# Down products one expert later, and expert weights in 4 MB units, in a float32 mixture-of-experts encoder layer

**Trace summary.** One profiled execution on the slowest core, in us unless ns is written; L12 is line 12 of the kernel. 1 busy time (PEld: TensorE's weight loads), 2 busy tenths in 40 slices (PEclk: granted clock), 3 DMA queues, 4 the chain that ended last, 5 costly groups with the idle time before them and its releaser, 6 DMA issues.

```text
span 1045.6 us, 12367 instructions
## 1 busy us (share of the span) xinstructions
PE 986.5 (94%) x4651; PEld 431.8 (41%) x4651; DVE 193.7 (19%) x485; ACT 129.8 (12%) x288; POOL 101.9 (10%) x185
## 2 busy tenths in 40 slices
PE   7999999999989899898989899898989899899997
PEld 4765534343434344243434333343434343243432
DVE  1351412121212111021212111021212111021212
ACT  1162111111101110001110110001110110011111
POOL 0100101010101001010101001010101001010000
PEclk9999999999989999999999999999999999899999
DMA  8892699999999999999999999999999999899994
GB/s 302 337 385 81 248 422 429 428 426 429 429 427 429 429 429 427 429 429 429 426 430 428 428 428 430 429 427 429 429 430 426 429 429 429 334 430 429 427 426 173
DMA packets 33630, 418.05 MB, mean 400 GB/s; under 512 B 4308, under 2 KB 5992, under 8 KB 8912
## 3 DMA queue, kind: packets, MB, share of 16 engines
q1 hardware_dynamic: 33616, 417.86, 94.7%
HBM read 416.78 MB, written 1.06 MB: 400 GB/s over the span
## 4 chain that ended last, share of the span: by engine, by line
PE 72%; DMA 26%; DVE 0%; SPq 0%; ACT 0%; issue 0%; DVEq 0%
PE bank L1067 28%; DMA dn<-in_w_down_dram 26%; PE bank L1102 20%; PE bank L1040 6%; PE bank L1079 4%; PE bank L943 3%; PE bank L1091 3%; PE bank L849 2%; PE bank L875 1%; PE bank L850 1%; PE bank L929 1%; PE bank L915 1%; PE bank L1111 0%; PE bank L1016 0%; PE bank L835 0%; PE bank L886 0%
## 5 line engine op out<-in xcount | busy, mean ns | idle before, releaser
L1067 PE MATMUL bank<-gu,xe 128*64 128x512 f32 x2048 | 446.6, 593 | 0.0
L1102 PE MATMUL bank<-dn,ae 128*64 128x512 f32 x1024 | 247.6, 635 | 43.4 <-DMA dn<-in_w_down_dram 42.3
L1067 PEld LDWEIGHTS bank<-gu,xe 128*64 128x64 f32 x2048 | 159.0, 137 | 281.8 <-issue 281.8
L757 DVE TENSOR_TENSOR guf<-bank,b_gu 128x512 f32<-128x512 f32 x64 | 44.0, 688 | 720.2 <-PE bank L1091 720.2
L1102 PEld LDWEIGHTS bank<-dn,ae 128*64 128x64 f32 x1024 | 76.6, 145 | 192.4 <-issue 154.3
L404 ACT ACTIVATE gu_sb<-bank 128x512 f32<-128x512 f32 x64 | 38.2, 597 | 413.6 <-PE bank L1067 413.6
L360 POOL COPY pick_now<-picks 128x4 f32 (+2 forms) x47 | 9.1, 193 | 788.7 <-PE bank L1111 778.6
L1079 PE MATMUL bank<-y_sb,scatter 64*128 64x512 f32 x256 | 72.0, 640 | 0.7 <-ACT y_sb L404 0.7
L1040 PEld LDWEIGHTS bank<-hot,x_sb 128*128 128x128 f32 x512 | 61.6, 196 | 11.8 <-issue 11.6
L1040 PE MATMUL bank<-hot,x_sb 128*128 128x128 f32 x512 | 64.5, 284 | 0.0
L1091 PEld LDWEIGHTS bank<-const,gu_sb 128*128 128x128 f32 x256 | 35.7, 209 | 49.7 <-ACT gu_sb L404 25.4
(11 more groups left out here) (136 smaller groups left out, 319.5 us busy)
## 6 DMA issues: line engine op xcount, KB each, us to landing
gu<-in_w_gate_up_dram SPq DMA_DIRECT2D x128, 2048.0 KB, 28.0
dn<-in_w_down_dram SPq DMA_DIRECT2D x64, 2048.0 KB, 24.1
w_in_sb<-in_w_in_dram SPq DMA_DIRECT2D x8, 640.0 KB, 10.2
w_out_sb<-in_w_out_dram SPq DMA_DIRECT2D x1, 4096.0 KB, 15.9
toep<-bias_rows_dram SPq DMA_DIRECT2D x1, 1536.0 KB, 8.0
const<-in_consts_dram SPq DMA_DIRECT2D x1, 1152.0 KB, 10.9
x_sb<-in_x_dram SPq DMA_DIRECT2D x2, 512.0 KB, 3.8
out_dram<-out_sb SPq DMA_DIRECT2D x4, 256.0 KB, 2.5
```

Source lines behind the costliest of these rows:

```text
L757: nc.vector.tensor_tensor(guf[:, :].rearrange("p (j c s) -> p j c s", j=2, c=4), T, bias, ALU.add).then_inc(turned_read, 1)
L1067: ins = mm(bank[n // 2][SLOTS * (n % 2):SLOTS * (n % 2 + 1), :].rearrange("q (m c) -> q m c", c=4), xe[:, 2 * k + r, p, :], by_part[:, r, ...
L1102: ins = mm(bank[3][SLOTS * n:SLOTS * (n + 1), :], ae[:, u, r % 2, r // 2, :], dn[u][:, r * D + n * HALF:r * D + (n + 1) * HALF], start=u = ...
```

**Timings so far.**

| what | value |
| --- | --- |
| device time, median of 3 (lowest to highest) | 1047.54 us (1047.29 to 1049.29) |
| the profiled execution: its own time | 1047.68 us |
| the profiled execution: its span | 1045.6 us |
| TensorE matmuls busy | 986.5 us, 94% of the span |
| VectorE, ScalarE, GpSimd busy | 193.7, 129.8, 101.9 us |
| granted TensorE clock, mean | 0.978 of full speed |
| read from HBM | 416.78 MB, 400 GB/s over the span |
| packets of all transfers | 33,630 |
| chain that ended last | PE 72%, DMA 26% |
| a 2 MB unit, issue to landing, median | 28.0 us (`gu`), 24.1 us (`dn`) |

**Task.**

```python
def moe_ffn(h, w_router, b_router, w_gate_up, b_gate_up, w_down, b_down):
    logits = (h @ w_router) + b_router                  # h: (256, 1024), logits: (256, 32)
    top_vals, top_idx = lax.top_k(logits, 4)
    gates = jax.nn.softmax(top_vals, axis=-1)
    ...
    def expert_block(args):
        tok, e = args
        xb = h_pad[tok]
        gu = xb @ w_gate_up[e] + b_gate_up[e]           # (1024, 2048)
        g = jnp.minimum(gu[:, ::2], SWIGLU_LIMIT)
        up = jnp.clip(gu[:, 1::2], -SWIGLU_LIMIT, SWIGLU_LIMIT)
        act = g * jax.nn.sigmoid(g * SWIGLU_ALPHA) * (up + 1.0)
        return act @ w_down[e] + b_down[e]              # (1024, 1024)
    ...
    # the rows, times their gates, are added to their tokens
x = x + moe_ffn(rmsnorm(x, norm2), ...)
```

**Change tried.** The units of expert weights have 4 MB in 128 rows of 32 KB: four slots for `w_gate_up`, one for `w_down`, the same bytes of SBUF in all. TensorE does the down products of expert n-1 behind the gate and up products of expert n, then the gates of n, the pick of the next pair, and the scatter of n-1. The queue's order follows: `w_down` of n behind `w_gate_up` of n+2, other orders for the last experts, and the last `w_down` comes in two halves of 2 MB that go to free `w_gate_up` slots. Ahead of the loop, the second expert's `w_gate_up` is loaded in two units where it was four, the first at the same place as before, the second where the last was; the load in between is gone. The gate and up products read groups of four columns at a stride of 16 elements, where it was 8. Smaller tensors (`norm2`, the router's weights, the biases) are laid out so that their rows match the new order. The core of the diff:

```diff
-UNIT = 4 * DE
-GU_UNITS, DN_UNITS = KD // 2, 2
+UNIT = 8 * DE
+GU_UNITS, DN_UNITS = KD // 4, 1
 HALF = 512
 SLOTS2 = 2 * SLOTS
 GU_RING = 2 * GU_UNITS
+LAST_DN = 2
...
-    gu = [sb(f"gu{q}", [UNIT], F32, 16 * q) for q in range(GU_RING)]
-    dn = [sb(f"dn{q}", [UNIT], F32, 128 + 16 * q) for q in range(DN_UNITS)]
-    b_gu_rows = sb("b_gu_rows", [DE], F32, 60)
+    gu = [sb(f"gu{q}", [UNIT], F32, 32 * q) for q in range(GU_RING)]
+    dn = [sb(f"dn{q}", [UNIT], F32, 128 + 32 * q) for q in range(DN_UNITS)]
...
-    w_gu_v = w_gate_up[0].rearrange("e (k p r) n -> e k p (r n)", p=P, r=2)
-    w_dn_v = w_down[0].rearrange("e (u p r) n -> e u p (r n)", p=P, r=4)
+    w_gu_v = w_gate_up[0].rearrange("e (k p r) n -> e k p (r n)", p=P, r=4)
+    w_dn_v = w_down[0].rearrange("e (u p r) n -> e u p (r n)", p=P, r=8)
...
-        for k in range(2):
-            load_gu(sp, 1, k, GU_UNITS + k)
+        load_gu(sp, 1, 0, GU_UNITS)
         sp.wait_ge(s["four_ps"], NT)
         sp.dma_start(b_down_sb[0:E, :], b_down[0]).then_inc(late_in, 16)
 
-        sp.wait_ge(s["pv_ps"], 2)
-        load_gu(sp, 1, 2, GU_UNITS + 2)
         sp.wait_ge(s["proj_ps"], 2 * NT)
         for u in range(DN_UNITS):
             load_dn(sp, 0, u)
         sp.wait_ge(s["logit_ps"], NT)
         load_gu(sp, 1, GU_UNITS - 1, GU_RING - 1)
...
-        def next_gu(g, p):
-            for k in range(GU_UNITS):
-                sp.wait_ge(gu_used, 2 * GU_UNITS * g + (GU_UNITS * p + k + 1))
-                load_gu(sp, (2 * g + (p + 2)) % E, k, GU_UNITS * p + k)
-
-        def next_dn(g, p):
+        def next_gu(g, n, units=range(GU_UNITS)):
+
+            for k in units:
+                sp.wait_ge(gu_used, 2 * GU_UNITS * g + (GU_UNITS * n + k + 1))
+                load_gu(sp, (2 * g + (n + 2)) % E, k, GU_UNITS * (n % 2) + k)
+
+        def next_dn(g, n):
+
             for u in range(DN_UNITS):
-                sp.wait_ge(dn_used, 2 * DN_UNITS * g + (DN_UNITS * p + u + 1))
-                load_dn(sp, (2 * g + (p + 1)) % E, u)
+                sp.wait_ge(dn_used, 2 * DN_UNITS * g + (DN_UNITS * (n - 1) + u + 1))
+                load_dn(sp, (2 * g + n) % E, u)
 
         sp.wait_ge(s["trips_ready"], 1)
-        pairs_less_1 = load_count(sp, 0)
         pairs_less_3 = load_count(sp, 1)
+        next_gu(0, 0)
+        next_gu(0, 1)
+        next_dn(0, 1)
         with sp.Fori(0, pairs_less_3) as g:
-            for p in range(2):
-                next_gu(g, p)
-                next_dn(g, p)
-        with sp.Fori(pairs_less_3, pairs_less_1) as g:
-            for p in range(2):
-                next_dn(g, p)
-                next_gu(g, p)
-        next_dn(pairs_less_1, 0)
+            for n in range(2, 4):
+                next_gu(g, n)
+                next_dn(g, n)
+        next_gu(pairs_less_3, 2, range(1))
+        next_dn(pairs_less_3, 2)
+        next_gu(pairs_less_3, 2, range(1, GU_UNITS))
+        next_dn(pairs_less_3, 3)
+        next_gu(pairs_less_3, 3)
+        next_dn(pairs_less_3, 4)
+        for q in range(LAST_DN):
+            sp.wait_ge(gu_used, 2 * GU_UNITS * pairs_less_3 + (4 * GU_UNITS + q + 1))
+            sp.dma_start(gu[q][:, 0:4 * D], w_dn_v[E - 1, 0][:, q * 4 * D:(q + 1) * 4 * D]).then_inc(gu_in[q], 16)
...
+        def rows_out(g, n, units=DN_UNITS):
+
+            a.wait_ge(dn_used, 2 * DN_UNITS * g + (DN_UNITS * (n - 1) + units))
+            copy(y_sb[:, :], bank[3][:, :]).then_inc(y_copied, 1)
+
+        def iteration(g, n):
+
+            i = 2 * g + n
+            begun = n > 0
 
             a.wait_ge(gu_half, i + 1)
             if begun:
                 a.wait_ge(turned, 2 * i)
             copy(gu_sb[:, 0, :], bank[0][:, :]).then_inc(gu_copied, 1)
-            a.wait_ge(gu_used, 2 * GU_UNITS * g + GU_UNITS * (p + 1))
+            a.wait_ge(gu_used, 2 * GU_UNITS * g + GU_UNITS * (n + 1))
             copy(gu_sb[:, 1, :], bank[1][:, :]).then_inc(gu_copied, 1)
             for half in range(2):
                 a.wait_ge(gate_ready, 2 * i + (half + 1))
                 nc.scalar.activation(half_sig[:, half, :], gate_c[:, half, :], ACT.Tanh, scale=ALPHA / 2).then_inc(sig_ready, 1)
+            if begun:
+                rows_out(g, n)
             a.wait_ge(scat_ps, i + 1)
             if begun:
                 a.wait_ge(scattered, i)
             copy(scatter[:, :], bank[2][:, 0:SEQ]).then_inc(scat_sb, 1)
-            a.wait_ge(dn_used, 2 * DN_UNITS * g + DN_UNITS * (p + 1))
-            copy(y_sb[:, :], bank[3][:, :]).then_inc(y_copied, 1)
...
             for a in range(2):
                 inputs(i % E, a, 2 * i + a)
-                if a == 0 and (not isinstance(i, int) or i > 0):
-                    v.wait_ge(dn_used, 2 * DN_UNITS * g + DN_UNITS * p)
+            if n > 0:
+                v.wait_ge(dn_used, 2 * DN_UNITS * g + DN_UNITS * n)
+            for a in range(2):
                 outputs(a, 2 * i + a)
-            if p == 1 and more:
-                rows(g + 1)
+            if n % 2 == 1 and more:
+                rows(g + (n + 1) // 2)
...
-        def pick(banks=(3, 0)):
+        def pick(copied=None):
 
             for b in range(2):
+                if b and copied is not None:
+                    pe.wait_ge(y_copied, copied)
...
-        def gate_up(g, p, first):
-
-            i = 2 * g + p
-            if not isinstance(i, int) or i > 0:
+        def gate_up(g, n):
+
+            i = 2 * g + n
+            if n > 0:
                 pe.wait_ge(turned_read, 2 * i)
-            if p == 0:
-                pe.wait_ge(rows_copied, 1 if first else 2 * g + 2)
             for k in range(GU_UNITS):
-                if first and k == GU_UNITS // 2:
-                    pe.wait_ge(rows_copied, 2)
-                slot = GU_UNITS * p + k
-                pe.wait_ge(gu_in[slot], 16 * g + 16)
-                by_part = gu[slot][:, :].rearrange("q (r a m h c) -> q r a h m c", r=2, a=2, h=2, c=4)
-                for r in range(2):
-                    for n in range(4):
-                        ins = mm(bank[n // 2][SLOTS * (n % 2):SLOTS * (n % 2 + 1), :].rearrange("q (m c) -> q m c", c=4), xe[:, 2 * k + r, p, :],
-                                 by_part[:, r, n // 2, n % 2], start=k == 0 and r == 0, stop=k == GU_UNITS - 1 and r == 1)
-                        if k == GU_UNITS - 1 and r == 1 and n == 1:
+                if n % 2 == 0:
+                    pe.wait_ge(rows_copied, 2 * g + (n + k + 1))
+                slot = GU_UNITS * (n % 2) + k
+                pe.wait_ge(gu_in[slot], 16 * g + (16 * (n // 2) + 16))
+                by_part = gu[slot][:, :].rearrange("q (r m a h c) -> q r a h m c", r=4, a=2, h=2, c=4)
+                for r in range(4):
+                    for q in range(4):
+                        ins = mm(bank[q // 2][SLOTS * (q % 2):SLOTS * (q % 2 + 1), :].rearrange("q (m c) -> q m c", c=4), xe[:, 4 * k + r, n % 2, :],
+                                 by_part[:, r, q // 2, q % 2], start=k == 0 and r == 0, stop=k == GU_UNITS - 1 and r == 3)
+                        if k == GU_UNITS - 1 and r == 3 and q == 1:
                             ins.then_inc(gu_half, 1)
                 ins.then_inc(gu_used, 1)
 
...
-        def down(g, p):
-
-            i = 2 * g + p
-            for u in range(DN_UNITS):
-                pe.wait_ge(act_ready, 2 * i + (u + 1))
-                pe.wait_ge(dn_in[u], 16 * i + 16)
+        def down(g, n):
+
+            i = 2 * g + n
+            pe.wait_ge(dn_in[0], 16 * i)
+            for r in range(8):
+                if r % 4 == 0:
+                    pe.wait_ge(act_ready, 4 * g + (2 * n + r // 4 - 1))
+                for h in range(2):
+                    ins = mm(bank[3][SLOTS * h:SLOTS * (h + 1), :], ae[:, r // 4, r % 2, r // 2 % 2, :], dn[0][:, r * D + h * HALF:r * D + (h + 1) * HALF],
+                             start=r == 0, stop=r == 7)
+            ins.then_inc(dn_used, 1)
+
+        def last_down(g, n):
+
+            pe.wait_ge(act_ready, 4 * g + 2 * n)
+            for q in range(LAST_DN):
+                pe.wait_ge(gu_in[q], 16 * g + (16 * (n // 2) + 16))
                 for r in range(4):
-                    for n in range(2):
-                        ins = mm(bank[3][SLOTS * n:SLOTS * (n + 1), :], ae[:, u, r % 2, r // 2, :], dn[u][:, r * D + n * HALF:r * D + (n + 1) * HALF],
-                                 start=u == 0 and r == 0, stop=u == DN_UNITS - 1 and r == 3)
+                    for h in range(2):
+                        ins = mm(bank[3][SLOTS * h:SLOTS * (h + 1), :], ae[:, q, r % 2, r // 2, :], gu[q][:, r * D + h * HALF:r * D + (h + 1) * HALF],
+                                 start=q == 0 and r == 0, stop=q == LAST_DN - 1 and r == 3)
                 ins.then_inc(dn_used, 1)
 
         def gates_by_slot(i):
...
             ins.then_inc(scat_ps, 1)
 
-        def iteration(g, p, first=False, more=True):
-
-            i = 2 * g + p
-            gate_up(g, p, first)
-            if first:
+        def iteration(g, n, more=True):
+
```

(197 more changed lines are left out.)

6 lines of the change are left out of this document (3 added, 3 removed).

**Effect.** New time over old: 1.0168, so slower.

The changed kernel takes 1066.09 us (median of 4 runs, 1062.86 to 1068.82) against 1047.41 us before (median of 4): ratio 1.0168, interval 1.0127 to 1.0209. It is slower; 1037 us had been forecast. The profiled execution took 1062.86 us, its span is 1060.8 us, 15.2 us more than before. The four times lie in two pairs: 1062.86 and 1063.61 us at a mean granted clock of 0.998, 1068.57 and 1068.82 us at 0.993. The profile is one of the first pair.

The account below looks back on a forecast made before the run. It took the weight stream as the bound: last weights land at 1024 us, 15 us of work behind gives span 1039, half of 6 us off for longer rows gives span 1036, time 1038; it predicted 1037 us, range 1030 to 1043.

Parts of the forecast that it names:

- TensorE's work, taken as unchanged: Expert stage: TensorE's work per expert, 13.73 us gate and up, 7.04 us down, 4 to 6 us small, is below 29.4 us load.
- some 4 to 6 us of small ones: Expert stage, mid-kernel: TensorE's small products per expert, counted beside 13.73 us of gate and up and 7.04 us of down products.
- What counts is when the stream starts, how fast it runs and what follows its end: Expert stage: stream starts at 113 us, runs at 428 GB/s, last weights land at 1024 us, 15 us follow: span 1039 us.
- the stream's hole near 895 us: Near 895 us the stream before stood nearly idle, some 5.7 us; the new order should not have that hole.
- Moving the down products by one expert saves nothing in the steady state: Mid-kernel: DMA engines are never idle at 428 GB/s, so moved down products only meet their wait elsewhere; saving nothing.
- Longer rows may also run faster: Weight stream: 32 KB rows at 431 GB/s against 428 for 16 KB take off another 6 us, half of it counted.
- 2.1 MB less on chip at the start: Stream start at 113 us, as before, but with only 12.58 MB on chip, as the load in between is gone.
- The single 4 MB slot refills too late: Strongest way to slower, `w_down` slot: each expert waits 1 us with stream dry, 31 us more, 1069 us; slower had chance 0.06.

**Why the prediction was wrong.**

The kernel became slower by 1.68% (1066.09 against 1047.41 us), and the main cause, half of the loss or a little more, is a stride: with 4 MB units the pick, the matmuls that gather token rows for each pair of experts, loads its stationary operand (the one that TensorE takes in before each matmul) at a stride of 4 float32 elements instead of 2, and its weight loads go from 196 to 329 ns each. With this stride put back alone in the changed kernel it took 1055.72 us (ratio to before 1.0085), and with this stride alone put into the kernel before, that took 1058.17 us (ratio 1.0106). The next largest part is the lag of the down products: alone, with all units at 2 MB, it took 1052.10 us (ratio 1.0049). The two losses alone add up to 0.0155 of the 0.0168.

- TensorE's work, taken as unchanged: this was the step that failed worst. The forecast counted "some 4 to 6 us of small ones" per expert beside the large products, as before, and never asked what the new row layout does to operands other than the expert weights. It makes each pick 7.46 us instead of 3.96, and the 16 picks together 57 us longer. Only 10 to 11 us of that reach the end: in mid-kernel the pick fills TensorE's wait for `w_down` (42.3 us before, 13.3 after), and what counts is the first pick, which delays the first expert, and the last two, where TensorE no longer waits for loads. The Trainium skill, SBUF — State Buffer, under Door 1: The DMA port swizzle, says that accesses to SBUF keep full bandwidth while consecutive ones fall into the same 16-byte line, at least two to a line, and that each step to a new line costs. By that rule, a stride of 2 float32 elements still puts two into a line and a stride of 4 only one, and the runs agree: 196 against 329 ns. The same note puts the stride that is free for float32 at 4 elements; here the load was already slow at 4, and the measurement decides.
- "What counts is when the stream starts, how fast it runs and what follows its end": this frame failed too. It had the last weights land at 1024 us and the last down products start there; they landed at about 1040 us, as loads waited for slots for some 16 us in all between 950 and 1020 us, and even that was not what set the end. The last 150 us are bound by TensorE. Before, its last wait for a load ended at 891.8 us with 153.8 us of its work to come; after, at 917.4 us with 143.4 us. Reordering the last loads so that the stream had no gap until 1000 us and ended 9 us earlier changed nothing: 1065.19 us. The gain that was forecast from closing the stream's hole near 895 us, where the stream of the kernel before stood nearly idle (5.7 us), was not there to be had: TensorE waited for no load after 891.8 us.
- "Moving the down products by one expert saves nothing in the steady state": true, but it is not free at the end. `w_down` of an expert now comes behind 8.39 MB more of the stream, 19.6 us at 428 GB/s, while only the gate and up products and the turns of one expert, 15.3 us, have been taken from behind it; and behind the last wait TensorE now waits four times for a copy of 0.6 us ahead of a scatter, where it was once. That is some 6 us by this sum; with the lag alone and all units at 2 MB the kernel took 1052.10 us, ratio 1.0049 (1.0029 to 1.0070), 5 us more.
- "Longer rows may also run faster", 431 GB/s: right. 16 KB rows ran at 428 to 429 GB/s, 32 KB rows at 430 to 433. From 135 us to the last wait (782 us, 0.8% faster) this is worth some 6 us, and it is already within the measured loss. (The forecast's own sum came to 1038 us; its last line says 1037.)
- 2.1 MB less on chip at the start, which is 4.9 us at 428 GB/s: too small. What sets the start is when the first slot comes free. The stream ran out of slots at about 133 us and waited; the first slot now comes free after 4 MB of products (6.9 us) and not after 2 MB (3.5 us), and 3.6 us later because of the first pick: at 135.2 us instead of 128.2, 7.0 us later.
- "The single 4 MB slot refills too late", the way named to the other side with 1069 us: the time came near it, but by another road. Between 200 and 900 us the DMA engines were busy throughout at 430 to 433 GB/s; the slot did not run the stream dry.

What stays open: the changed kernel with the old stride (1.0085) and the lag alone (1.0049) differ by some 4 us, which would be the price of the larger units net of the faster stream. The code and the traces name two terms for it: the down products now wait for a whole `w_down` of 4 MB, where the first 2 MB were enough to begin (4.9 us of the stream at 428 GB/s), and the first slot comes free after 4 MB of products (3.4 us later); less the 6 us of the faster stream that is some 2 us, an estimate. With these terms the last wait should end 19.6 + 4.9 + 7.0 - 6 = 25.5 us later than before; it ended 25.6 us later. But the intervals of the two runs overlap (1.0056 to 1.0115, 1.0029 to 1.0070), and no run had large units without the lag, so this part is argued and not shown. Nor was it tried why two of four runs of the changed kernel took 5 us more at a clock of 0.993.

**What to carry to other kernels.**

When rows are packed longer for the DMA, follow the new order into every operand that shares it: one that TensorE loads as stationary at twice the stride can cost more than the longer rows give. In a kernel whose middle is bound by loads, find the last wait for a load and count the work behind it; extra work ahead of that point hides in waits, behind it every microsecond of that engine counts, and filling holes of the stream there gave nothing here. A software lag moves its load back in the stream by all that now goes ahead of it; compare that with the work that it takes from behind the wait.

**What was seen of the hardware.**

A float32 stationary load of 128 by 128 took 196 ns at a stride of 2 elements and 329 ns at a stride of 4, with the matmul that goes with it at 281 and 397 ns (medians), the same in both kernels where it was set. The moving operand did not mind: 512 columns in runs of four elements took 593 ns (kernel before) and 595 ns (the lag alone) with the runs 8 elements apart, and 595 ns at 16. One queue of loads from HBM ran at about 410 GB/s with 4 KB rows, 428 to 429 with 16 KB and 430 to 433 with 32 KB; the transfers doubled with the rows, from 2 to 4 MB, and which of the two made the difference was not tried. Where the longer picks filled TensorE's waits, the mean granted clock rose from 0.978 to 0.998, with the stride alone put into the kernel before as in the changed kernel: the matmuls of the down products, some of which had run at a lower clock after a wait (0.57 of full speed at 894 to 898 us, near the lower of its two levels, 1.2 and 2.4 GHz), went from 635 ns in the mean to 596 and 595.
